# Third block's up weights asked for in two halves, around the first gather, in a two-layer encoder with mixture-of-experts

**Trace summary.** The page is one execution under the profiler, slowest core; times in us unless marked ns, Lnnn a source line. Parts: engine busy times, 40 slices in busy tenths (PEclk is TensorE's granted clock), DMA queues, the critical chain, the costliest instruction groups (busy, mean ns, idle before and its releaser), DMA issues.

```text
span 1336.5 us, 19671 instructions
## 1 busy us (share of the span) xinstructions
PE 1289.1 (96%) x7402; PEld 634.9 (48%) x7402; DVE 574.5 (43%) x1071; ACT 305.4 (23%) x658; POOL 124.0 (9%) x205
## 2 busy tenths in 40 slices
PE   9899999999999999999999999999999999999998
PEld 7533443334343334788777544443444334333333
DVE  5723344333343334754419543543434333334333
ACT  5211111111111114443436432211111111111111
POOL 1000000000000001132233210000000000000000
PEclk9889999999999999999999999899999999999999
DMA  9999999999999999122058512999999999999996
GB/s 370 373 363 418 425 428 425 428 429 427 429 427 426 427 425 379 52 91 97 34 174 273 183 32 79 383 361 418 427 426 429 426 428 428 428 427 428 427 425 251
DMA packets 53284, 458.59 MB, mean 343 GB/s; under 512 B 8111, under 2 KB 9391, under 8 KB 27886
## 3 DMA queue, kind: packets, MB, share of 16 engines
q1 hardware_dynamic: 41102, 425.96, 76.6%
q0 software_dynamic: 9616, 23.95, 5.5%
q10 hardware_dynamic: 2512, 7.93, 1.6%
HBM read 454.40 MB, written 11.26 MB: 348 GB/s over the span
## 4 chain that ended last, share of the span: by engine, by line
PE 90%; DMA 3%; issue 3%; DVE 2%; ACT 2%; POOL 0%; ACTq 0%; POOLq 0%; DVEq 0%
PE ps L2107 34%; PE ps L2138 11%; PE ps L2116 9%; PE ps L2117 8%; PE ps L1910 3%; PE ps L1911 3%; PE ps L1912 3%; PE ps L2536 3%; PE ps L2099 2%; PE ps L2125 1%; DMA ring<-in_rel_bias_reversed 1%; PE ps L2470 1%; PE ps L2486 1%; PE ps L1996 1%; DMA xn<-xT 1%
## 5 line engine op out<-in xcount | busy, mean ns | idle before, releaser
L1659 DVE TENSOR_TENSOR x<-x,ps 128x1024 f32<-128x1024 f32 (+1 forms) x150 | 177.7, 1215 | 222.6 <-PE ps L2138 221.5
L2107 PE MATMUL ps<-ring,xT 128*64 128x512 f32 x352 | 164.5, 617 | 11.5 <-issue 9.9
L1673 DVE SCALAR_TENSOR_TENSOR nat<-nat,slot_gate,ps 64x256 f32<-64x256 f32 x128 | 86.0, 672 | 194.7 <-ACT nat L1123 164.8
L2108 PE MATMUL ps<-ring,xT 128*64 128x512 f32 x352 | 164.7, 618 | 0.0
L2107 PE MATMUL ps<-pair,xT 128*64 128x512 f32 x352 | 159.1, 601 | 4.3 <-issue 4.3
L2138 PE MATMUL ps<-y_parts,hot 64*128 64x512 f32 (+1 forms) x1200 | 161.1, 402 | 0.0
L2108 PE MATMUL ps<-pair,xT 128*64 128x512 f32 x352 | 159.2, 602 | 0.0
L2107 PE MATMUL ps<-third_pair,xT 128*64 128x512 f32 x320 | 146.8, 607 | 6.8 <-issue 6.8
L1123 ACT ACTIVATE nat<-ps 64x512 f32<-64x512 f32 x62 | 36.8, 594 | 488.9 <-PE ps L2108 488.9
L2108 PE MATMUL ps<-third_pair,xT 128*64 128x512 f32 x320 | 146.9, 608 | 0.0
L2117 PE MATMUL ps<-qk,hidT 128*64 128x512 f32 x320 | 144.9, 595 | 0.0
(11 more groups left out here) (270 smaller groups left out, 1716.2 us busy)
## 6 DMA issues: line engine op xcount, KB each, us to landing
qk<-in_moe_w_down SPq DMA_DIRECT2D x40, 2048.0 KB, 28.4
ring<-in_moe_w_down SPq DMA_DIRECT2D x22, 2048.0 KB, 26.3
ring<-in_moe_w_gate SPq DMA_DIRECT2D x20, 2048.0 KB, 23.6
ring<-in_moe_w_up SPq DMA_DIRECT2D x20, 2048.0 KB, 28.3
third_pair<-in_moe_w_gate SPq DMA_DIRECT2D x20, 2048.0 KB, 22.5
third_pair<-in_moe_w_up SPq DMA_DIRECT2D x20, 2048.0 KB, 27.1
pair<-in_moe_w_gate SPq DMA_DIRECT2D x18, 2048.0 KB, 25.1
pair<-in_moe_w_up SPq DMA_DIRECT2D x18, 2048.0 KB, 29.5
```

The lines of the kernel that those rows point to most:

```text
L1659: return V.tensor_tensor(x[0:n, i, :], x[0:n, i, :], ps[0:n, bank:bank + 2, :].rearrange("p b c -> p (b c)"), ALU.add)
L1673: last = V.scalar_tensor_tensor(out=out[u * BLK:(u + 1) * BLK, :].rearrange("s (k p) -> s k p", k=n), in0=act_rows[:, u * n:(u + 1) * n, : ...
L2107: mm(ps[BLK:P, GU_BANK, :], rows, gate[:, at], start=(k == 0), stop=(k == KT - 1))
L2108: last = mm(ps[0:BLK, GU_BANK, :], rows, up[:, at], start=(k == 0), stop=(k == KT - 1))
```

**Old kernel.**

| what | value |
|---|---|
| median of 3 runs | 1335.31 us (1335.01 to 1335.44) |
| profiled execution: its time, and its span | 1338.36 us, 1336.5 us |
| TensorE matmul (PE) busy | 1289.1 us, 96% |
| VectorE (DVE), ScalarE (ACT), GpSimd (POOL) busy | 574.5, 305.4, 124.0 us |
| moved | 458.59 MB, mean 343 GB/s |
| chain of waits that ended last | PE 90%, DMA 3%, issue 3%, DVE 2%, ACT 2% |

**Reference program.**

```
xt = rms_norm(x, norm_ffn[i])                  # 544 rows x 1024
expert, gates = route(xt @ w_r1, xt @ w_r2)    # group, then top 2 of its 8 experts
for each block of rows of one expert e:
    xb = xt[tok]                               # gathered rows
    hidden = silu(xb @ w_gate[e]) * (xb @ w_up[e])     # 1024 -> 512
    y[tok] += gate * (hidden @ w_down[e])              # 512 -> 1024
```

**Patch.** The up weights of block 2 are asked for in two halves of 1 MB. The first half is issued once the rows are stored (`xn_stored`); the second is issued once the first gathered rows have landed (`first_in`), as the whole was before. Each half adds 16 to the semaphore `up_in[2]`, so that TensorE's waits on it count 16 more per layer. Both layers run this code.

```diff
+        def up_landed(l, s, turn):
+
+            return landed(l, s, turn) + (16 * (l + 1) if s == 2 else 0)
+
...
                 sp.wait_ge(logitsT_ps, 2 * (l + 1))
                 load_gate(l, 2, 2)
                 sp.wait_ge(xn_stored[l], 16 * NT)
-                sp.wait_ge(first_in, 16 * (l + 1))
-                load_up(l, 2, 2)
+                for part in (slice(0, SLOT // 2), slice(SLOT // 2, SLOT)):
+                    if part.start:
+                        sp.wait_ge(first_in, 16 * (l + 1))
+                    sp.dma_start(up_slots[2][:, part], weights(wu, 2 + l * NEXP)[:, part]).then_inc(up_in[2], 16)
...
                     pe.wait_ge(gate_in[s], landed(l, s, turn))
-                    pe.wait_ge(up_in[s], landed(l, s, turn))
+                    pe.wait_ge(up_in[s], up_landed(l, s, turn))
```

**Forecast.** The prediction took the weight stream at 427 GB/s to bound the expert stage, with start delays kept. It added contention with the first gathers, 1335.3 + 0.4 + 1.7 = 1337.4 us, between 1334.3 and 1340.5.

**After the run.** About level: a run takes 0.37% more time than it did.

| | median | range | runs |
|---|---|---|---|
| kernel before | 1335.29 us | 1334.96 to 1335.44 | 5 |
| changed kernel | 1340.46 us | 1339.18 to 1343.08 | 5 |

The ratio is 1.0037, with a 95% interval from 1.0024 to 1.0049: slower by 4.9 us (3.2 to 6.5). The two profiled executions hide most of the difference. That of before took 1338.36 us, 3.1 us over its median, and that of the changed kernel took 1339.18 us, its fastest. Their spans, 1336.5 and 1337.4 us, differ by only 0.9 us. So the traces are read here for what happened at each place, and the timed runs for what it is worth.

What follows compares the result with a forecast made beforehand.

Steps and rivals of the forecast that it cites:

- The weight stream sets the time, and a delay at its start is kept: Expert stage: transfer engines are full at 427 GB/s, so whatever delays the weights at the start lasts to the layer's end.
- The idle transfer time that is filled is not won: Loads behind the first gather: with 1.05 MB less they run dry earlier and wait longer for TensorE; gain near 0.
- The way in which the kernel would have become faster: First gathers: packets slip between weight packets at no cost, dry spells shrink; saves about 2.8 us, 1332.5 us; faster: chance 0.11.
- Contention in layer 0: First gather of layer 0: it already shares the engines with a gate load (0.76), so the early half adds 0.4 us.
- Contention in layer 1: First gather of layer 1: it has the engines alone, the extra half lasts 2.5 us, so 1.7 us is added.

**Why the prediction was right, and which of its sizes was off.**

The forecast was slower by 2.1 us, 1337.4 us, between 1334.3 and 1340.5. The measured time is 1340.46 us, 5.2 us over the median before (4.9 us, 3.2 to 6.5, by the ratio). Direction and mechanism held; the size was less than half. That the time fell inside the range, by 0.04 us, is luck. The chances leant the other way, too: 0.51 stood on a change within 0.2%, and 0.38 on slower, which is what came, by 0.37%.

**Main cause.** Asking for 1.05 MB of weights before the first gathered rows have landed makes that gather slower, and everything in the layer hangs on it. In the trace the gather took 7.53 us instead of 5.33 in layer 0 and 3.88 us instead of 2.73 in layer 1, 3.35 us in all, and TensorE waited 5.1 us for the two instead of 1.9. With both halves put behind the gather the cost was gone: ratio 1.0010 (0.9999 to 1.0022) in one job and 0.9997 (0.9987 to 1.0008) in another. With the early half in layer 0 alone it was 2.9 us more, in layer 1 alone 2.4 us more, with the whole load early in both layers 8.3 us more.

**The weight stream sets the time, and a delay at its start is kept.** Right. A gather made late by two GpSimd memsets, with no byte beside it, landed 2.4 to 3.2 us later over both layers, by which trace it is set against, and cost 2.4 us (1.2 to 3.5). In layer 1 the time from the release of block 1's first half to the end was 448.2 to 448.5 us in seven of eight traces, whose release moments lay 8 us apart; in the eighth the engines were full around the release, which came earliest after the gather, and the stream got no further than before the change. For layer 0 only the timed runs show it (2.9 us, 1.6 to 4.1, with the early half there alone): in single traces, chance differences of 1.5 and 1.3 us behind the release cover a delay of that size.

**The idle transfer time that is filled is not won.** Right. During layer 1's gather the engines went from 16 to 401 GB/s, and later, around the moment at which TensorE released the next slot, their share fell to 0.11 and 0.06. The same bytes had only changed places with idle time. The way in which the kernel would have become faster, the gather's packets slipping between the weights at no cost, did not happen in any run. The 2.8 us that I gave this way were also more than its own windows held: the idle shares shown there for both layers add up to 1.75 us.

**Contention in layer 0, taken as 0.4 us.** This is the step that was mis-sized. I argued that the gather already shared the engines with a gate load, so that more bytes behind that load would hardly matter. The gather grew by 2.2 us, and the load into block 1's first half went out 2.2 us later; with the early half in layer 0 alone the time grew by 2.9 us (1.6 to 4.1). The landing says it without the chance of the issue moment: 64.64 to 65.47 us in four traces with nothing early in layer 0, 67.25 and 67.39 us in the two with the half early there. The gate load was ending while the gather was under way: before the change the DMA share was 0.76 from 61 to 62 us, and then (us; busy time of PE, PEld, DVE, ACT, POOL; granted clock; DMA share; GB/s)

```profile
62.00:63.00 1.00, 1.00 (x2) 0.06 (x1) 0.90 (x4) 0.00 (x0) 0.00 (x0) 0.50 0.79 229
63.00:64.00 1.00, 0.53 (x1) 0.00 (x0) 0.86 (x6) 0.00 (x0) 0.00 (x0) 0.85 0.23 57
64.00:65.00 1.00, 0.32 (x3) 0.32 (x4) 1.00 (x2) 0.00 (x0) 0.00 (x0) 1.00 0.07 29
```

The load was about to leave the engines free, and the early half took exactly that away. After the change the share falls only here:

```profile
66.00:67.00 1.00, 0.00 (x0) 0.00 (x0) 0.97 (x4) 0.00 (x0) 0.00 (x0) 1.00 0.37 94
67.00:68.00 1.00, 0.57 (x5) 0.57 (x6) 0.86 (x6) 0.00 (x0) 0.00 (x0) 1.00 0.09 33
```

**Contention in layer 1, taken as 1.7 us.** The gather grew by 1.15 us; with the early half in layer 1 alone the time grew by 2.4 us (0.9 to 4.0), an interval that holds both numbers. With the whole load early it grew by 4.5 us.

The Trainium skill says in "DMA: Bandwidth & Descriptors", section "Queues, rings and completion order", that a transfer engine takes turns between the queues that have work, one packet at a time. The traces here show little of such turns. In four of the five landings looked at, the gather was done only in the window in which the share had fallen to 0.10 or less: at 64.64 us before and 67.39 us after in layer 0 (the lines above), and in layer 1 at 870.45 us with the half early and at 874.01 us with the whole load early:

```profile
870.00:871.00 1.00, 0.50 (x5) 0.50 (x5) 0.86 (x6) 0.00 (x0) 0.00 (x0) 1.00 0.10 37
...
873.00:874.00 1.00, 0.00 (x0) 0.00 (x0) 0.93 (x4) 0.00 (x0) 0.00 (x0) 0.50 0.07 21
```

Only with the whole load early in layer 0 did it land, at 66.77 us, while the engines were still full:

```profile
66.00:67.00 1.00, 0.19 (x2) 0.19 (x2) 0.90 (x4) 0.00 (x0) 0.00 (x0) 0.50 0.99 307
67.00:68.00 1.00, 0.95 (x8) 0.76 (x7) 0.96 (x3) 0.01 (x1) 0.00 (x0) 0.50 0.91 246
```

**What stays open.** The longer gathers explain 3.35 of the 4.9 us. Their sum lies inside the interval (3.2 to 6.5), and no run here isolates a second cause. The kernel with the whole load early lies above its gathers, too (8.3, or 7.1 us by the medians, against 6.6 us). The clock of TensorE is no candidate that the two traces of the comparison support: in layer 0 it was at the lower of its two levels, 1.2 GHz, from about 67 to 70 us and 81 to 84 us before, and in one longer stretch from 69 to 75 us after, and the way from the gathered rows' landing to the release of block 1's first half was 20.3 us before and 19.8 us after; in layer 1 it was 18.6 us in both. But it does vary: over all eight traces that way took 18.6 to 20.3 us in layer 0 and 16.9 to 20.2 us in layer 1. In layer 1 it was 16.9 us in the trace whose clock stayed at the full level, and 19.8 us with the whole load early, where TensorE first stood still for 5 us and its clock was then at the lower level from 872 to 880 us. Whether a longer wait for the gather brings such a loss more often, no run here shows.

**What to carry to other kernels.**

Idle transfer time beside a small transfer that everything waits for was not free room here. Before filling such room, look for the next moment at which the queue runs dry: if there is one, bytes moved forward may only move the idle time, as they did here. When adding up contention, count what the engines would have been doing at the end of the small transfer, not only at its start; here a load that was about to end (share 0.76, then 0.23) hid that the room behind it was needed by the gather. Compare the moment at which a transfer lands, and not only its length, when its issue moment differs between traces. And compare a profiled execution's own time with the medians before trusting the difference of two spans: here they gave 0.9 us where five timed runs of each kernel gave 4.9.

**What the runs showed of the hardware that I had not expected.**

With 1.05 and 2.1 MB early, the gather of layer 0 took 7.53 and 7.36 us: past the first half, more bytes did not slow it. In layer 1 the same step took it from 3.88 to 7.27 us. In layer 0 it landed with the engines' share still at 0.91 to 0.99, in layer 1 only when the share had fallen to 0.07. The traces do not say why the same code behaves differently in the two places.

Beside the tail of the gate load, with nothing early, the gather of layer 0 landed at nearly the same moment whenever it was issued: issued at 58.74 us it took 6.73 us, issued at 60.37 us it took 4.82 us, and it landed at 65.47 and 65.19 us. Its length says little there; its landing says what it cost.

The stretch from the release of block 1's first half in layer 0 to the first of the last writes of `x` with which the expert stage ends took either 438.9 to 439.0 us (five traces) or 440.5 to 441.0 us (three), with nothing between. One and the same kernel (both halves late) showed 440.5 us in one job and 438.9 us in the other. A difference of 1.5 us between two single traces of this kernel is therefore no evidence, and it hid two thirds of the delay of layer 0 in the first comparison: 2.2 us at the release, 0.8 us at the end of the layer (525.37 and 526.15 us). From there to the gather of layer 1 the trace of before took another 0.85 us more, and the rest was gone.
